# A hybrid decoder layer on eight cores: the first norms in one run, the x weights loaded by columns, and the gated norm of a chunk later in VectorE's order

## The edit

- ScalarE squares tiles 0 to 7 into a scratch (sqx, a part of xs_p that is not written until later), so that the square of a tile no longer waits for the transposes two tiles back; all eight tiles are normed ahead of the convolution, on ScalarE and VectorE alike.
- The first x block of w_xbc is laid out by columns of 128, and loaded in four transfers, the later three issued when x tiles 1, 3 and 4 have landed, each with a semaphore of its own. The load of the second block waits for tile 6 instead of tile 3.
- TensorE norms in PSUM banks 0 to 3; steps 0 to 3 go to banks 4 to 7, one each, with the norms of tiles 4 to 7 between them.
- The own tiles are normed from step 7 on instead of step 3.
- The broadcast of gate_norm moves from the constants at the start to behind x tile 10. Two sample transposes move behind the first unit of the q stage.
- In a chunk, VectorE does ymix of the chunk before after hn(2c+1,1), not before hn(2c+1,0), and xw of the next chunk after yd(c,1), not before.

```diff
-    w_xbc = din("w_xbc", [3, 128, NK, 512])
+    w_xbc = din("w_xbc", [3, 128, 4, NK, 128])
+    sqx = xs_p[:, 4:6, :].rearrange("p t c -> p (t c)")
-    NA = {3: 8, 5: 9, 7: 10, 10: 11, 12: 12, 14: 13, 16: 14, 19: 15, 22: 16}
+    NA = {7: 8, 8: 9, 10: 10, 12: 11, 14: 12, 16: 13, 18: 14, 20: 15, 22: 16}
+    XT = {4: (), 5: (0,), 6: (1, 2), 7: (3, 4), 8: (5, 6)}
...
     def pe_front():
         for t in range(4):
-            pe_norm('in', t, FR)
-        for n in range(NX):
+            pe_norm('in', t, LO)
+        for n in range(4):
+            pe.wait_ge(*at(XSEM[n], 'x0', n))
+            if n == 0:
+                pe.wait_ge(*at('dve.nT', 'in', 3, 1))
+            pe_xb(n, (4 + n,))
+            if n >= 1:
+                pe_norm('in', 3 + n, LO)
+        pe_norm('in', 7, LO)
+        for n in range(4, NX):
...
-            if n >= 2:
-                pe_xtr(n - 2)
-            if 1 <= n < 4:
-                pe_norm('in', 3 + n, FR)
+            for k in XT.get(n, (n - 2,)):
+                pe_xtr(k)
...
-        pe_xtrs(8)
-        pe_xtrs(9)
     def pe_qstage():
+            if u == 0:
+                pe_xtrs(8)
+                pe_xtrs(9)
...
     def act_norm_a(tag, t):
-            if t >= 2:
+            if t >= 8:
                 act.wait_ge(*at('pe.ntr', tag, t - 2, 1))
-        act.activation(out=xn_of(tag, t)[0:rows], in_=src[0:rows], func=AF.Square,
+        act.activation(out=sqx if tag == 'in' and t < 8 else xn_of(tag, t)[0:rows], in_=src[0:rows], func=AF.Square,
     def act_norm_b(tag, t):
+        if tag == 'in' and 2 <= t < 8:
+            act.wait_ge(*at('pe.ntr', tag, t - 2, 1))
     def act_front():
-        act.dma_start(out=gn, in_=gnorm.partition_broadcast(128)).then_inc(*sig('cst2', 'all', by=16))
-        for t in range(5):
-            if t < 4:
+        for t in range(9):
+            if t < 8:
                 act_norm_a('in', t)
...
-            if n < 4:
-                act_norm_a('in', 4 + n)
-                act_norm_b('in', 4 + n)
     def dve_front():
-        for t in range(4):
+        for t in range(8):
             dve_rstd('in', t)
-            if t >= 1:
-                dve_nT('in', t - 1)
-        dve_nT('in', 3)
+            if t >= 2:
+                dve_nT('in', t - 2)
+        dve_nT('in', 6)
+        dve_nT('in', 7)
         dve.wait_ge(*at('cst2', 'all'))
...
     def dve_chunks():
             dve_hn(2 * c, 1)
-            if c >= 1:
-                dve_ymix(c - 1, 128)
             dve_hn(2 * c + 1, 0)
             dve_att(c, 2)
             dve_yd(c, 128, 0)
             dve_hn(2 * c + 1, 1)
+            if c >= 1:
+                dve_ymix(c - 1, 128)
+            dve_yd(c, 128, 1)
             if c < 7:
                 dve_xw('o', c + 1)
-            dve_yd(c, 128, 1)
     def pool_front():
-        load_w('x0')
-        pool.wait_ge(*at('act.xn', 'in', 3))
+        for c4 in range(4):
+            if c4 >= 1:
+                t = (1, 3, 4)[c4 - 1]
+                pool.wait_ge(*at('x%d' % t, t))
+            pool.dma_start(out=wxb[0][:, c4], in_=w_xbc[0, :, c4]).then_inc(*sig(XSEM[c4], 'x0', c4, by=16))
+        pool.wait_ge(*at('act.xn', 'in', 6))
         load_w('x1')
     def sp_program():
         for t in range(17):
             load_x(t)
+            if t == 10:
+                sp.dma_start(out=gn, in_=gnorm.partition_broadcast(128)).then_inc(*sig('cst', 'gn', by=16))
```

More of the change, by code:

```diff
@@ L239, in build @@
     W_AT = A.top
-    wxb = A.ring("wxb", 3, [128, NK, 512], BF16)
+    wxb = A.ring("wxb", 3, [128, 4, NK, 128], BF16)
     DK_AT = A.top
@@ L385, in build @@
             'wo0': 'we', 'wo1': 'wf', 'wo2': 'wg', 'wo3': 'we', 'xk': 'wg', 'xv': 'we', 'xq': 'wf'}
+    XSEM = ('wg0', 'wg1', 'wu0', 'wu1')
     def wslot(name):
@@ L507, in pe_ktr, with pe_xb @@
         pe.transpose(bankb(b)[:, 0:rows], kbb_of(i)[0:rows], identb[0:rows, 0:rows]).then_inc(*sig('pe.kvp', 'ktr', i))
-    def pe_xb(n):
+    def pe_xb(n, ring=FR):
         g, cc = ORDER[n]
-        wcol = ks(wxb[cc // 4][:, :, (cc % 4) * 128:(cc % 4 + 1) * 128])
+        wcol = ks(wxb[cc // 4][:, cc % 4])
         src = hTp[:, :, g * 512:(g + 1) * 512] if g < 2 else hT[:, :, (g - 2) * 512:(g - 1) * 512]
-        b = pe_bank(FR, ('xb', n), ('act.tap', n))
+        b = pe_bank(ring, ('xb', n), ('act.tap', n))
         pe_acc(bank(b), wcol, ks(src)).then_inc(*sig('pe.xb', n))
     def pe_ch(cc):
-        wcol = ks(wxb[2][:, :, (cc % 4) * 128:(cc % 4 + 1) * 128])
+        wcol = ks(wxb[2][:, cc % 4])
         b = pe_bank(FR, ('ch', cc), ('act.ch', cc))
@@ L561, in pe_front @@
         for t in range(4):
-            pe_norm('in', t, FR)
-        for n in range(NX):
+            pe_norm('in', t, LO)
[8 more added lines that the diff above has]
+        for n in range(4, NX):
             g, cc = ORDER[n]
             m = n - NP
-            if n == 4:
-                pe_norm('in', 7, FR)
             if m == 0:
@@ L573, in pe_front @@
                 pe_kv(9)
-            if n in (0, 8, 16):
+            if n in (8, 16):
                 pe.wait_ge(*at(*wsem('x%d' % (n // 8))))
@@ L1147, in act_front @@
         for i in range(4):
-            act.dma_start(out=hvs[:, i, :], in_=hv[i].partition_broadcast(128)).then_inc(*sig('cst2', by=16))
-        act.dma_start(out=gn, in_=gnorm.partition_broadcast(128)).then_inc(*sig('cst2', 'all', by=16))
+            act.dma_start(out=hvs[:, i, :], in_=hv[i].partition_broadcast(128)).then_inc(*sig('cst2', *(('all',) if i == 3 else ()), by=16))
         act.wait_ge(*at('dve.one', 'const'))
-        for t in range(5):
-            if t < 4:
+        for t in range(9):
+            if t < 8:
                 act_norm_a('in', t)
@@ L1641, in dve_front @@
                 dve_steps_b('s', 1, TS, 8, dt_o[0:TS, 8:9, :])
[L1642 to L1645, removed]
             if n - 3 in NA:
@@ L1648, in dve_front @@
             dve_conv(n)
-            if n < 4:
-                dve_rstd('in', 4 + n)
             if n in NA:
@@ L1741, in dve_ymix @@
     def dve_ymix(c, rows):
+        if c == 0:
+            dve.wait_ge(*at('cst', 'gn'))
         dve.wait_ge(*at('act.gstd', c))
@@ L2002, in load_w @@
         n = src.shape[2]
+        if name in ('x1', 'x2'):
+            for c4 in range(4):
+                pool.dma_start(out=dst[:, c4], in_=src[:, c4]).then_inc(*sig(*sem, by=16))
+            return
         for k0 in range(0, NK, 4):
@@ L2352, in block_weights @@
         f0 += nf
-    return dict(w_dk=kb(dk, 272)[0], w_xbc=kb(w[:, COL_XBC:COL_XBC + 1536], 512), w_z=kb(w[:, COL_Z:COL_Z + 1024], 512),
+    return dict(w_dk=kb(dk, 272)[0], w_xbc=np.ascontiguousarray(kb(w[:, COL_XBC:COL_XBC + 1536], 128).reshape(3, 4, 128, NK, 128).transpose(0, 2, 1, 3, 4)), w_z=kb(w[:, COL_Z:COL_Z + 1024], 512),
                 w_q=kb(w[:, cols], 512), w_out=kb(g('w_out'), 512), w_xq=kb(g('w_xq'), 512)[0], w_xk=kb(g('w_xk'), 512)[0],
```

## The computation

```python
def rmsnorm(x, w):
    y = x * rsqrt(mean(x * x, -1) + EPS);  return y * w

def mixer(h, ...):                       # h = rmsnorm(x, norm_mix), 2048 wide
    z, xbc, dt_raw, q, k, v = split(h @ w_in)
    xbc = silu(causal_conv(xbc))         # 4 taps, 1536 channels
    xs, bm, cm = split(xbc)              # 1024, 256, 256
    y, ssm_new = ssd_scan(xs, dt, a, bm, cm, h0)     # chunks of 128 tokens
    y = y + xs * d_skip
    y = rmsnorm(per group of 512: y * silu(z), gate_norm)
    ...
    return concat([y, att]) @ w_out, ...
```

## The kernel as it stood

| | before |
|---|---|
| time, median of 3 runs | 2050.34 us |
| profiled execution | 2050.63 us |
| its span on the slowest core | 2049.5 us |
| spans of the eight cores | 2025.0 to 2049.5 us |
| TensorE matmul busy | 1771.0 us (86%) |
| VectorE busy | 770.8 us (38%) |
| ScalarE busy | 596.8 us (29%) |

### One profiled run, no edit

How to read it: one execution, slowest core, us unless ns; L and a number is a source line. 1 busy time by engine, 2 the same in 40 slices (tenths; PEclk the granted TensorE clock), 3 DMA queues, 4 the chain that set the end, 5 groups by cost and what they waited for, 6 DMA issues and landing times.

```text
span 2049.5 us, 33955 instructions; the slowest of 8 cores (2025.0 to 2049.5 us)
## 1 busy us (share of the span) xinstructions
PE 1771.0 (86%) x12710; PEld 1007.2 (49%) x12868; DVE 770.8 (38%) x1467; ACT 596.8 (29%) x891; POOL 365.4 (18%) x554
## 2 busy tenths in 40 slices
PE   2578888788787699886699998999999989999997
PEld 1235454333333344442344595447844764584464
DVE  1466765437666422417611132112311321141127
ACT  3788552235556301734720000000000000000004
POOL 0000111036566300022102011110201022021100
PEclk9799999898888699997899999999999999999998
DMA  8461346112212586469334236431733264155434
GB/s 217 96 141 53 48 70 108 18 42 73 71 53 73 113 175 132 115 97 140 50 65 69 40 66 96 83 67 27 110 67 63 42 104 79 25 74 103 72 83 175
DMA packets 72413, 173.94 MB, mean 85 GB/s; under 512 B 10528, under 2 KB 19488, under 8 KB 68640
## 3 DMA queue, kind: packets, MB, share of 16 engines
q0 software_dynamic: 55616, 111.24, 34.1%
q1 hardware_dynamic: 15632, 59.87, 9.1%
q10 hardware_dynamic: 1008, 0.67, 0.1%
HBM read 263.58 MB, written 21.42 MB: 139 GB/s over the span
## 4 chain that ended last, share of the span: by engine, by line
PE 66%; ACT 9%; DMA 8%; issue 8%; DVE 7%; POOL 1%; ACTq 0%; DVEq 0%; POOLq 0%; SPq 0%
PE ps L472 55%; DMA wu<-w_up 3%; PE ps L629 2%; PE ps L617 2%; ACT xn L1059 2%; PE ps L644 2%; DMA gn<-gnorm 2%; DMA vc_b<-cv 2%; DVE cacc L1530 1%; PE ps L690 1%; PE ps L689 1%; DVE rden L1884 1%; DMA wblk<-cmk 1%; ACT cacc L1090 1%; ACT L1062 1%
## 5 line engine op out<-in xcount | busy, mean ns | idle before, releaser
L472 PE MATMUL ps<-mixT,wg 128*128 128x512 bf16 (+1 forms) x2074 | 349.3, 320 | 20.8 <-DMA wu<-w_up 17.5
L472 PE MATMUL ps<-mixT,wu 128*128 128x512 bf16 (+1 forms) x2068 | 342.7, 316 | 2.3
L1423 ACT ACTIVATE sg<-ps 128x512 f32<-128x512 f32 x132 | 62.4, 473 | 879.9 <-PE ps L472 876.3
L1460 DVE TENSOR_TENSOR aT<-sg,ps 128x512 bf16<-128x512 f32 x132 | 70.2, 532 | 590.0 <-PE ps L472 589.5
L472 PE MATMUL ps<-wd,aT 128*128 128x256 bf16 x2432 | 271.0, 273 | 4.8 <-DVE aT L1460 3.7
L472 PEld LDWEIGHTS ps<-mixT,wg 128*128 128x128 bf16 x2112 | 162.9, 99 | 190.2 <-issue 28.7
L472 PEld LDWEIGHTS ps<-wd,aT 128*128 128x128 bf16 x2432 | 235.6, 98 | 32.5 <-issue 5.7
L472 PEld LDWEIGHTS ps<-mixT,wu 128*128 128x128 bf16 x2112 | 161.3, 98 | 166.1
L1460 DVE TENSOR_TENSOR resid<-resid,ps 128x256 f32<-128x256 f32 (+1 forms) x344 | 156.8, 463 | 175.1 <-PE ps L472 172.5
L472 PE MATMUL ps<-wblk,mixT 128*128 128x512 bf16 (+1 forms) x563 | 127.5, 384 | 2.2 <-ACT mixT L1261 1.5
L1530 DVE SCALAR_TENSOR_TENSOR cacc<-cbuf,cw,cacc 128x512 f32<-128x512 f32 x132 | 99.1, 751 | 73.0 <-ACT cacc L1090 63.2
(11 more groups left out here) (300 smaller groups left out, 2063.2 us busy)
## 6 DMA issues: line engine op xcount, KB each, us to landing
wg<-w_gate POOLq DMA_DIRECT2D x88, 256.0 KB, 7.6
wu<-w_up POOLq DMA_DIRECT2D x88, 256.0 KB, 11.2
wd<-w_down POOLq DMA_DIRECT2D x50, 320.0 KB, 6.0
xin<-xo SPq DMA_DIRECT2D x8, 1024.0 KB, 6.1
h0f<-sssm SPq DMA_DIRECT2D x16, 512.0 KB, 4.7
s_ssm<-h0f SPq DMA_DIRECT2D x16, 512.0 KB, 2.9
wblk<-w_out POOLq DMA_DIRECT2D x16, 512.0 KB, 14.8
xin<-xo SPq DMA_DIRECT2D x32, 256.0 KB, 8.9
```

Of the source, the lines that this page charges most:

```text
L472: i = pe.matmul(out, lhsT=lhs[k], rhs=rhs[k], start=(k == 0), stop=(k == n - 1))
L1423: act.activation(out=sg[k % 2][:, 0:gsz], in_=bank(B.of[('fg', n, c2, gi)])[:, 0:gsz], func=AF.Silu).then_inc(*sig('act.sg', n, c2, gi))
L1460: dve.tensor_tensor(out=out, in0=in0, in1=in1, op=op).then_inc(*sig(*(mark or ('dve.step',))))
```

## A guess before measuring

The prediction took ScalarE and its waits to bound the front stage until about 92 us. It summed 28 us for the front and 16 for the chunks to 44 us, so about 2006 us, range 1983 to 2035.

## Timing with the edit

The edit saved 0.74% of the run time.

| | before | after |
|---|---|---|
| time, median | 2051.06 us | 2038.68 us |
| ratio to before, 95% interval | | 0.9926, 0.9898 to 0.9954 |
| profiled execution | 2050.63 us | 2039.70 us |
| its span on the slowest core | 2049.5 us (core 0) | 2038.5 us (core 4) |
| spans of the eight cores | 2025.0 to 2049.5 us | 1999.4 to 2038.5 us |

A forecast was written before the change was run, and what follows sets the result against it.

The forecast's parts named there:

- the front: Front stage: norms run ahead of the convolution start step 4 34 to 38 us earlier; less about 8 taken back, 28 us.
- the chunks: Seven chunks: sample states and y sums run in VectorE's 3.27 us wait for the gated norm's root; 23 us, counted 16.
- Step 4: Front, first step on tiles 4 to 7: to begin at 54 to 58 us instead of 91.83.
- The first tile: Start of the front: with less weight traffic ahead, the first x tile lands at about 10 us instead of 14.
- the last scalings: Front, ScalarE: eight tiles at about 4.7 us make 38 us; last scaled tile at 48 to 53 us.
- the take-back: Front: leftover ScalarE and VectorE work for steps 0 to 3 and two own norms among later steps cost about 8 us.
- The rest should only shift: Kernel outside the front and the chunks' gain: only shifts in time, with no term in the 44 us sum.
- The strongest other way: ScalarE, nine own norms with two table loads each, paces steps 7 to 23; 2032 us; chance of within 2%: 0.41.

## Review

### Why the prediction was wrong

The forecast was 44 us: 28 from the front, 16 from the chunks. The main cause of the miss is that the chunks gave nothing, since the prediction took a wait of VectorE for time of the chunk; the second is that the front gave 18 us. With VectorE's old order in the chunks put back and the rest of the change kept, the kernel takes 0.9931 of the time before, against 0.9926 with the whole change, and the eight chunks 240.3 us instead of 241.2. The front's lead, 30.9 us on the mean of the cores at step 8, has shrunk to 18.2 us when the front ends; 14.8 us of it are left at the end of the kernel, and 12.4 us in the median time, which is the slowest core's.

**The chunks, forecast at 16 us, measured at none.** VectorE stood 3.27 us for the gated norm's root, and the prediction let the work behind it run in that time, so that a chunk would be shorter by it. But this was idle time of an engine whose work, moved into it, was not what the chunk waited for next. The wait did vanish, and the first y sum came 0.7 us after the root's end instead of 3.6. But ymix, the gated norm's product, now ends later, so TensorE's transposes of it waited 1.90 us. And xw (the x of the next chunk times its weights) and the state products now run beside GpSimd, where they took 1.95 instead of 1.23 us and 5.14 instead of 3.44, so that TensorE waited 1.17 us for attention's last part behind them. In the first chunk, which has no ymix to move, the new order cost 2.5 us outright (30.2 us instead of 27.7, and 27.6 with GpSimd's work cut); the last chunk gave 1.9 back. Either wait was then taken away: the one for ymix by letting TensorE do its transposes in the next chunk, the one for attention by leaving out most of two GpSimd operations. With either left the chunk stayed at 30.7 us, with both gone it was 28.5.

The GpSimd part of this is shown: with its two operations cut to 16 of 1024 columns, xw took 1.27 us and the state products 1.28. The Trainium skill, page SBUF — State Buffer, section "SBUF: two separate sides", says that VectorE and GpSimd share a pair of ports, that a VectorE operation with two inputs in SBUF and a GpSimd operation that reads SBUF exclude each other there, and that the later one stands until the earlier ends. The trace agrees: xw, begun at 576.02 us, ended at 577.97, 1.1 us behind the GpSimd operation that had begun before it, and the second state product ended at 583.03, 0.55 us behind GpSimd's product of 580.13 to 582.48; both have two such inputs. The y sum at 575.16, with one input in PSUM, ran beside GpSimd and took 0.69 us, as it does without.

**TensorE's clock was left out.** The prediction's sum has no term for it. In each chunk TensorE runs at 1.2 GHz behind its waits, in the changed kernel for 6.82 us (granted clock 0.50), with only GpSimd cut for 10.24 us. There the decay sums (four matmuls of 128x512 in f32) took 3.62 us instead of 2.75, and the 1.17 us that the vanished wait gave were gone again: from the start of ymix's transposes to those of attention's last part TensorE took 9.07 us with the wait gone and 9.05 with it. So the chunk's time is held by the two waits together with the clock; the runs do not separate these. Five kernels with different waits (before, changed, the old order put back, and either wait taken away) all come to 30.7 or 30.8 us a chunk, which the waits by themselves do not explain.

**The front, counted at 28 us, measured at 18.** The mechanism was right: with the norms in one run ScalarE loads two tables up to step 4 where it loaded seven (core 4). Two sizes were off. Step 4, the first step on tiles 4 to 7, was to begin at 54 to 58 us and began at 67.45. The first tile had landed at 13.47 us, not at 10, and later tiles waited for their transfers too, the longest 3.34 us; the first steps waited for VectorE (6.31 us ahead of step 0, since VectorE's write of tile 3 stood behind the root of tile 5, which had not landed in time); and the last scalings waited on TensorE behind those steps, so that the last ended at 60.67 us instead of 48 to 53. And the take-back, put at 8 us, was 13, from 30.9 to 18.2: 3.6 us between steps 8 and 9, where ScalarE does the end of one own norm and the beginning of the next without a pause, 4.0 between steps 19 and 21, for which no run shows the cause, and 6.0 at step 24, which waited for tile 15; 0.9 came back between these. With tile 15's norm a step earlier and nothing else changed, the front ended 5.0 us earlier; the kernel took 2033.7 us, 0.9902 of before, in an interval that overlaps the changed kernel's. Between 100 and 160 us ScalarE is busy for 58.25 of 60 us, so the steps there can hardly run faster.

**"The rest should only shift" held roughly.** Of 18.2 us at the end of the front 1.8 go before the first chunk and 2.6 in it, 1.9 come back in the last, 0.9 go elsewhere, and 14.8 are left at the end on the mean core. No run looks for the cause of the 1.8.

The strongest other way that the prediction named, at 2032 us, was that ScalarE paces steps 7 to 23, takes back most of the front's lead, and the chunk gains little. It comes nearest. But 12.7 of 30.9 us were taken back, 6.0 of them by the wait for tile 15 and not by ScalarE's pace, and the chunk gained nothing at all.

### What to carry to other kernels

Idle time of an engine ahead of an operation is worth its length only if nothing else holds the loop: before moving work into it, follow the loop round (here ymix, TensorE, silu, root, ymix) and look for the second wait as well, and for the clock at which the work behind the waits runs. Moving work on VectorE changes what runs beside it on GpSimd, so the moved operation has to be priced at its duration in the new company. When a lead is won early, follow it by marks at fixed steps of both traces: the step at which it drops points to its cause, as step 24 did here.

### What the runs showed of the hardware

In the feed-forward part one core of every neighbouring pair (0 and 1, 2 and 3, 4 and 5, 6 and 7) is slower than the other. From its first gate or up matmul to the last of them it takes, in the changed kernel, 945.6 to 950.6 us against 931.3 to 934.0, in the kernel before 946.4 to 952.1 against 932.4 to 935.8. Which one it is changes from run to run; in all these pairs it was the one that began that part later after its own start, by 2.5 to 8 us. The longest waits of TensorE for a transfer there, cores 4 and then 5 of the changed kernel (waits: engine, line, what it waited for, us in total, times, longest):

```profile
PE ps L481 <- DMA wu<-w_up: 17.6, 4, 4.7
...
PE ps L481 <- DMA wu<-w_up: 8.5, 4, 3.3
```

So 9.1 us of the difference of some 16 us is waiting for weights. The Trainium skill, page HBM Reference, section "Specifications (TRN2)", says that two neighbouring cores share one memory's bandwidth; these rows fit that, but no run here separated the two cores, and why the later one loses stays open. The time is the slowest core's, and so that of the slower core of some pair: in the profiled executions the mean end moved by 14.8 us, the slowest by 11.0.
